# A mixture-of-experts and context kernel: the down weights of 14 of 16 experts go to ScalarE's DMA queue

## The chip, the cores and the metric

The kernel runs on one core of one Trainium2 chip. The metric is the device time of one execution in microseconds (us). Engines are written as in the profile: PE is TensorE's matmul, PEld its weight load, DVE is VectorE, ACT is ScalarE, POOL is GpSimd, SP is SyncE. "SPq" and "ACTq" are the two engines' programs where they issue DMAs; each has a hardware queue of its own, q1 for SP and q10 for ACT.

## What is computed

Two blocks in a row on 256 tokens of width 1024, all in 32-bit floats. The first block has two layers, each a mixer (retention and a gated recurrence) and then a mixture of 16 experts, which is where the change lies:

```python
affinity = jax.nn.softmax((xn @ w_router).astype(jnp.float32), axis=-1)
gate, idx = lax.top_k(jnp.swapaxes(affinity, 1, 2), cap)         # cap = 32 tokens per expert
xe = jax.vmap(lambda xb, ib: xb[ib])(xn, idx)
hid = (jax.nn.silu(jnp.einsum('becd,edf->becf', xe, w_gate))
       * jnp.einsum('becd,edf->becf', xe, w_up))
ye = jnp.einsum('becf,efd->becd', hid, w_down) * gate[..., None].astype(xn.dtype)
```

Each expert has three matrices of 1024 x 1024 (4 MB each) and sees 32 tokens. The second block is a pooling layer with an MLP and an attention layer with an MLP; it also carries 256 context tokens, whose own pooling and MLP do not depend on the first block. The kernel does that context work between the experts.

## The kernel before

Weights stream through a ring in SBUF of seven slots (tile `ring`) of 2 MB (four more slots exist only near the start of a layer's experts). A table written when the program is built gives each 2 MB item a slot and the item that must have been used before it. PE raises the counter `weights_used` when it has used an item; whoever loads the next item of that slot waits for that count.

An expert `e` has six items: 0 and 1 are the first halves of gate and up, 2 and 3 the second halves, 4 and 5 the two halves of down. This text calls 0 and 1 the first pair, 2 and 3 the second pair, and writes (15, 3) for item 3 of expert 15. In experts 3 and 6 to 13 of layer 0, and 3 to 10 and 13 of layer 1, a seventh item follows: weights of the context work.

PE's program (loop at L1151) runs per expert: gate and up as each pair lands (L939), the turn of the hidden rows (L954), down half by half (L974), then the context matmuls if this expert has any (L1069 and L1087 for its MLP, L1104 for keys and values). Every fourth expert also has the sums of a group (L996). ACT's part of an expert (loop at L1734) is the silu, which waits for both pairs, and the copy of the turned hidden rows, `hid_T`, with norms and copies for the context ahead of it in some experts, and a copy of the group's result `y_e` behind it in every fourth. ACT, DVE and POOL record their operations through a helper, so these all show L467.

All of these loads are issued by SP, in one program order (loop at L2920), each behind the wait for its slot:

```python
def load(name, sources, view):
    slot = items[name][0]
    if free_at[name]:
        sp.wait_ge(weights_used, free_at[name])
    for out_, src in zip(view(slot_of(slot)), sources):
        sp.dma_start(out_, src).then_inc(landed[slot], 16)       # L2816
...
for e in range(NEXP):
    for n in (2, 3, 0, 1, 4, 5) if e == 0 else range(6):
```

So per expert SP issues gate, up, gate, up, down, down, context. After expert 15 of layer 0 it goes on with the mixer's weights of layer 1; after expert 15 of layer 1 with `final_g`, a piece of `w_ada`, the pooling bands, `w_pool`, `pool_scale` and the first weights of the second block's MLP. A wait of SP on an early item holds up all later ones. ACT issued only small loads before: the context's `pool_scale` row (tile `ctx_gate_row`), 4 KB for each of 128 partitions, is one of them. An item of gate, up or down is 16 KB for each of 128 partitions.

Of the kernel before, what the change touches and what calls it, by code (L numbers as in the profile page):

```python
# [32 lines left out]
P = 128  # L33
# [8 lines left out]
NEXP = 16  # L42
# [75 lines left out]
def build_program(nc, x, cols, w_in, w_out, w_router, w_gate, w_up, w_down, final_g, ctx_x, w_ada,  # L118
# [185 lines left out]
    def S_(name):  # L304
        if name not in sems:
            sems[name] = es.enter_context(nc.semaphore(name))
        return sems[name]

    landed = [S_(f"landed{i}") for i in range(RING1 + 4)]
    weights_used = S_("weights_used")  # L310
# [16 lines left out]
    items, free_at, count = {}, {}, [0, [0] * (RING1 + 4), [0] * (RING1 + 4)]  # L327
# [11 lines left out]
    for layer in range(DEPTH):  # L339
        rounded_free.append(count[2][4:6])  # L340
        a, b, c, d = sorted(range(4), key=lambda slot: count[2][slot])
# [44 lines left out]
    def wait_landed(pe, name):  # L386

        slot, _, value = items[name]
        pe.wait_ge(landed[slot], value)
        return slot_of(slot)  # L390

    def slot_of(slot):

        if slot in (LATE, EARLY):
            return (late, early_late)[slot - LATE][:, :]
        return ring[:, slot, :] if slot < RING1 else extra[:, slot - RING1, :]
# [32 lines left out]
    def full(eng, name):  # L429

        bank, sem, value = where_is[name]
        eng.wait_ge(sem, value)
        return psum[bank]

    def freed(eng, name):

        eng.wait_ge(*read_by[name])

    def free(ins, name):

        ins.then_inc(bank_free[where_is[name][0]], 1)
# [12 lines left out]
    class InTurn:  # L454
# [25 lines left out]
        def free(self, _, name):  # L480

            self.then_inc(read_by[name][0], 1, read_by[name][1])
# [952 lines left out]
    def _(act):  # L1435
# [31 lines left out]
        def root_table():  # L1467
            step(f(spare[:, :], eps[:, :], ACT.Sqrt))
# [56 lines left out]
        for l in range(DEPTH):  # L1525
# [208 lines left out]
            for e in range(NEXP):  # L1734
                g, i = divmod(e, GROUP)
                ctx_step(e)
                ps = full(act, ("gu", l, e))
                f(silu_g[:, :], ps[:, 0:256], ACT.Silu).then_inc(S_("silu_g_ready"), 1)
                if e == NEXP - 1:
                    root_table()  # L1740
                for part in range(2):
                    if i == GROUP - 1:
                        name = ("gt", l, g, part)
                        ps = full(act, name)
                        free(f(GT[:, 2 * part:2 * part + 2, :],
                               ps[:, :].rearrange("p (a t) -> p a t", a=2), ACT.Copy), name)
                    if part == 0:
                        name = ("ht", l, e)
                        ps = full(act, name)
                        free(f(hidT[:, :, :], ps[:, 0:S].rearrange("p (a b) -> p a b", a=2),  # L1750
                               ACT.Copy), name)
                if i == GROUP - 1:
                    name = ("py", l, g, 0)
                    ps = full(act, name)
                    free(f(Y[:, 0:512], ps[:, :], ACT.Copy), name)
# [196 lines left out]
    def _(dve):  # L1952
# [110 lines left out]
        for l in range(DEPTH):  # L2063
# [217 lines left out]
            def marks_of(part):  # L2281

                _, first, end, _ = SPREADS[part]
                cols_ = slice(first * CAP, end * CAP)
                name = ("spread", l, part)
                ps = full(dve, name)
                for t in range(NT):
                    ins = ts(onehot[:, t, cols_], ps[:, cols_], K("token")[:, t:t + 1], None,
                             ALU.is_equal)
                    if t == 0:  # L2290
                        tick(ins)
                free(ins, name)
# [513 lines left out]
    def _(sp):  # L2806
# [20 lines left out]
        for l in range(DEPTH):  # L2827
            def early(name):


                what, owner, n = name
                if what == "mix":
                    kind = PROJECTIONS[n]
                    src = w_in[l, :, kind * 512:(kind + 1) * 512]
                else:
                    src = (w_ada if what == "ada" else w_out)[owner, :, n * 512:(n + 1) * 512]
                if name == ("mix", l, 0):
                    halves = src.rearrange("(a c p) n -> a p c n", a=2, p=P)
                    if free_at[name]:
                        sp.wait_ge(weights_used, free_at[name])  # L2840
                    whole = eight(slot_of(items[name][0]))[0]
                    sp.dma_start(whole[:, 0:4, :], halves[0]).then_inc(S_("first_landed"), 16)
                    sp.dma_start(whole[:, 4:8, :], halves[1]).then_inc(landed[items[name][0]], 16)
                else:
                    load(name, chunked(src), eight)
                if name == ("mix", 0, 0):
                    sp.dma_start(ident_all[:, P:], consts[:, P:]).then_inc(S_("tables"), 16)
                    sp.dma_start(AD[:, :, :].rearrange("p a b -> p (a b)")[:, 0:len(LEVELS) * P],
                                 masks).then_inc(S_("masks"), 16)
# [8 lines left out]
            def load_expert(e, n):  # L2858

                if e == 0 and n < 2:  # L2860
                    load(("moe", l, e, n), [w[l, 0, :, :].rearrange(
                        "(p a k) f -> a p (k f)", p=P, a=4)[n] for w in (w_gate, w_up)],
                         lambda s_: [s_[:, 0:SLOT // 2], s_[:, SLOT // 2:]])
                else:
                    load(("moe", l, e, n), [expert_source(e, n)], lambda s_: [s_])

            FIRST_OWN = next(n for n in range(6) if items[("moe", l, 0, n)][0] == RING1 - 1)
# [22 lines left out]
            def load_ctx(what):  # L2890

                if what == "pool":
                    load(("ctx", what), [w_pool.rearrange("g (k p) e -> p (g k) e", p=P)],
                         lambda s_: [s_[:, 0:2048].rearrange("p (c e) -> p c e", c=8)])
                elif what == "kv":
                    load(("ctx", what), chunked(w_qkv[:, 1024:1536]), eight)
                elif what % 2 == 0:
                    at_ = what // 2 * 512
                    load(("ctx", what), chunked(w_mlp_in[0, :, at_:at_ + 512]), eight)
                else:  # L2900
                    at_ = what // 2 * 512
                    load(("ctx", what), chunked(w_mlp_out[0, at_:at_ + 512, :]), four)
# [3 lines left out]
            def ctx_rows_and_bands():  # L2906

                sp.wait_ge(weights_used, items[("moe", l, 0, 3)][1] + 1)
                if l == 0:
                    sp.dma_start(cx[:, :, :], ctx_x.rearrange("(t p) d -> p t d", p=P)).then_inc(  # L2910
                        S_("ctx_landed"), 16)
                    sp.dma_start(cband[:, :, :, :].rearrange("p a b c -> p (a b c)"),
                                 bands).then_inc(S_("ctx_band_landed"), 16)
                else:
                    sp.wait_ge(S_("ctx_saved"), 32)
                    for what, signal, part in ((cx, "ctx_landed", 0), (cy, "ctx_y_landed", 1)):
                        sp.dma_start(what[:, :, :], saved[part].rearrange("(t p) d -> p t d", p=P)
                                     ).then_inc(S_(signal), 16)

            for e in range(NEXP):  # L2920
                for n in (2, 3, 0, 1, 4, 5) if e == 0 else range(6):
                    if (e, n) == (1, 2):
                        full(sp, ("logit", l, NT - 1))
                        load_expert(1, 4)
                    if (e, n) == (2, 1):
                        ctx_rows_and_bands()
                    if (e, n) not in ((0, FIRST_OWN), (0, 5), (1, 3), (1, 4)):
                        load_expert(e, n)
                    if (e, n) == (0, 3):
                        freed(sp, ("hgrn_o", l, NT - 1))  # L2930
                        sp.dma_start(wr[:, :, :], w_router[l].rearrange("(p c) e -> p c e", c=KC)
                                     ).then_inc(S_("router_landed"), 16)
                        load_expert(0, 5)
                        for piece in ADA_REST[l][2:]:
                            early(("ada", *piece))
                    if (e, n) == (0, 1):
                        load_expert(1, 3)
                if e in CTX_MID[l]:
                    load_ctx(CTX_MID[l][e])
# [151 lines left out]
```

## Time and profile before

| | before |
|---|---|
| median of 3 runs | 1961.66 us (1961.28 to 1964.45) |
| profiled execution, its own time | 1965.25 us |
| span of the profiled execution | 1963.5 us |
| PE busy | 1695.7 us (86%) |
| DVE busy | 790.7 us (40%) |
| ACT busy | 523.8 us (27%) |
| moved by q1 (SP) / q10 (ACT) | 626.88 MB / 0.84 MB |
| mean DMA rate over the span | 320 GB/s |

The profiled execution is 3.6 us above the median and lies 1.75 us above its own span. The two layers' experts run from about 215 to 706 us and from about 905 to 1413 us; the mixers lie before each, the second block after. A wait of an engine is read from the brackets at the end of a timeline row: how long the engine sat idle before it, and what ended that.

### The profile page before, as it was taken

How to read it: one execution, taken by the hardware profiler on the slowest of the kernel's cores; microseconds unless marked ns; L12 is line 12 of the kernel's file. 1: busy time of each engine (PE TensorE's matmuls, PEld its weight loads, DVE VectorE, ACT ScalarE, POOL GpSimd, SP SyncE). 2: the span in 40 equal slices, each digit the busy share in tenths (PEclk: the TensorE clock that was granted, in tenths of full speed). 3: DMA queues.
4: the chain of work that ended last, by engine and by line, in shares of the span. 5: the costliest groups of instructions: out<-in, count | busy, mean ns of one | idle time of the engine just before them, and what ended most of it. 6: DMA issues, size and time to landing. Idle time of an engine off the chain costs nothing.

```text
span 1963.5 us, 26105 instructions
## 1 busy us (share of the span) xinstructions
PE 1695.7 (86%) x10880; PEld 1128.7 (57%) x10880; DVE 790.7 (40%) x1203; ACT 523.8 (27%) x796; POOL 29.6 (2%) x27
## 2 busy tenths in 40 slices
PE   7999877689788679998878887967579999899998
PEld 6877433245354259776343543522269995448897
DVE  6595312011111054964111111120167776647776
ACT  5633112100000047242110000031254343444342
POOL 0000000000000000000000000000030000000000
PEclk9999789789999889998989899998989999999999
DMA  9479999999999995579999999999955464315541
GB/s 356 159 271 342 427 429 423 425 423 422 422 425 421 428 392 192 215 279 417 427 423 421 426 422 421 426 428 423 406 188 186 174 226 159 129 45 202 182 178 57
DMA packets 125937, 629.11 MB, mean 320 GB/s; under 512 B 5136, under 2 KB 7824, under 8 KB 100368
## 3 DMA queue, kind: packets, MB, share of 16 engines
q1 hardware_dynamic: 125264, 626.88, 79.5%
q8 instruction: 73, 1.20, 0.2%
q10 hardware_dynamic: 576, 0.84, 0.1%
q14 instruction: 24, 0.20, 0.0%
HBM read 624.56 MB, written 3.15 MB: 320 GB/s over the span
## 4 chain that ended last, share of the span: by engine, by line
PE 56%; DMA 33%; DVE 4%; ACT 4%; SPq 2%; issue 1%; POOL 0%; DVEq 0%; ACTq 0%; POOLq 0%
DMA ring<-in_w_up 14%; PE bank L559 9%; PE bank L560 9%; PE bank L561 9%; DMA ring<-in_w_mlp_in 8%; DMA ring<-in_w_mlp_out 5%; PE bank L1069 5%; DMA ring<-in_w_down 5%; PE bank L939 4%; PE bank L1087 4%; PE bank L1301 2%; PE bank L572 2%; PE bank L1418 1%; PE bank L974 1%; PE bank L715 1%; SPq L2961 1%
## 5 line engine op out<-in xcount | busy, mean ns | idle before, releaser
L939 PE MATMUL bank<-ring,xeT 128*32 128x512 f32 x1920 | 263.4, 696 | 107.0 <-DMA ring<-in_w_up 106.8
L939 PEld LDWEIGHTS bank<-ring,xeT 128*32 128x32 f32 x1920 | 68.0, 120 | 287.8 <-issue 287.3
L467 ACT ACTIVATE silu_g<-bank 128x256 f32<-128x256 f32 x32 | 12.3, 384 | 695.8 <-PE bank L939 695.8
L467 DVE TENSOR_TENSOR hid_e<-silu_g,bank 128x256 f32<-128x256 f32 x32 | 13.5, 421 | 371.6 <-ACT silu_g L467 371.6
L2523 DVE TENSOR_TENSOR w_low<-ring,w_high 128x1024 fp32r<-128x1024 f32 x128 | 152.9, 1237 | 17.4 <-ACT w_high L1815 10.8
L1815 ACT ACTIVATE w_high<-ring 128x1024 fp32r<-128x1024 f32 x128 | 126.4, 1050 | 91.0 <-PE bank L561 85.0
L559 PE MATMUL bank<-x_high,w_high 128*128 128x256 f32 x512 | 145.2, 284 | 4.7 <-DVE x_low L467 2.3
L1069 PE MATMUL bank<-ctx_xT,ring 128*128 128x256 f32 x512 | 122.1, 403 | 26.4 <-DMA ring<-in_w_mlp_in 26.4
L560 PE MATMUL bank<-x_low,w_high 128*128 128x256 f32 x512 | 144.8, 283 | 0.0
L561 PE MATMUL bank<-x_high,w_low 128*128 128x256 f32 x512 | 144.7, 283 | 0.0
L1087 PE MATMUL bank<-ring,ctx_hid 128*128 128x512 f32 x256 | 125.9, 655 | 20.8 <-DMA ring<-in_w_mlp_out 20.8
L974 PE MATMUL bank<-ring,hid_T 128*32 128x256 f32 x1920 | 117.8, 390 | 27.9 <-DMA ring<-in_w_down 20.1
L1069 PEld LDWEIGHTS bank<-ctx_xT,ring 128*128 128x128 f32 x512 | 103.2, 203 | 45.9 <-DMA ring<-in_w_mlp_in 30.3
L559 PE MATMUL bank<-w_high,xs_high 128*128 128x512 f32 x256 | 105.9, 414 | 4.9 <-DVE xT_low L467 4.1
L467 DVE TENSOR_TENSOR w_low<-ring,w_high 128x2048 fp32r<-128x2048 f32 x44 | 100.9, 2292 | 19.6 <-ACT w_high L467 15.4
L1087 PEld LDWEIGHTS bank<-ring,ctx_hid 128*128 128x128 f32 x256 | 53.0, 210 | 91.8 <-issue 66.3
L974 PEld LDWEIGHTS bank<-ring,hid_T 128*32 128x32 f32 x1920 | 58.3, 111 | 77.9 <-DMA ring<-in_w_down 29.9
L560 PE MATMUL bank<-w_low,xs_high 128*128 128x512 f32 x256 | 102.5, 400 | 0.0
L561 PE MATMUL bank<-w_high,xT_low 128*128 128x512 f32 x256 | 102.3, 400 | 0.0
L559 PE MATMUL bank<-w_high,hid_high 128*128 128x512 f32 x256 | 101.0, 395 | 0.0
L561 PE MATMUL bank<-w_high,hid_low 128*128 128x512 f32 x256 | 101.0, 394 | 0.0
L560 PE MATMUL bank<-w_low,hid_high 128*128 128x512 f32 x256 | 100.9, 394 | 0.0
(273 smaller groups left out, 2606.0 us busy)
## 6 DMA issues: line engine op xcount, KB each, us to landing
ring<-in_w_down SPq DMA_DIRECT2D x60, 2048.0 KB, 30.4
ring<-in_w_up SPq DMA_DIRECT2D x60, 2048.0 KB, 24.4
ring<-in_w_gate SPq DMA_DIRECT2D x60, 2048.0 KB, 21.8
ring<-in_w_ada SPq DMA_DIRECT2D x24, 2048.0 KB, 9.5
ring<-in_w_mlp_in SPq DMA_DIRECT2D x24, 2048.0 KB, 8.7
ring<-in_w_mlp_out SPq DMA_DIRECT2D x24, 2048.0 KB, 8.3
ring<-in_w_in SPq DMA_DIRECT2D x16, 2048.0 KB, 9.5
ring<-in_w_out SPq DMA_DIRECT2D x4, 2048.0 KB, 7.8
```

What stands on the lines that cost most here:

```text
L467: self.ins, self.mine = op(*args, **kw), "none"
L559: mm(ps, lh, rh, start=first, stop=False, skip_group_check=True)
L560: mm(ps, lh, rl, start=False, stop=False, skip_group_check=True)
L561: return mm(ps, ll, rh, start=False, stop=last, skip_group_check=True)
L572: ins = mm(ps[32 * g:32 * g + 32, :], cT[:, 2 * g + k, :], w[:, 2 * g + k, :], start=k == 0, stop=k == 1)
L939: ins = mm(ps[32 * j:32 * j + 32, :], xeT[:, g % 2, c, i * CAP:(i + 1) * CAP], w[:, :, k, j, :, :], start=c == 0, stop=c == KC - 1, skip_g ...
L974: ins = mm(banks[q // 2][rows_, at_:at_ + 256], hidT[:, j, 32 * block:32 * block + 32], w[:, c, 256 * q:256 * (q + 1)], start=(n, c) == (0 ...
L1069: ins = mm(ps[:, (j % 2) * S:(j % 2 + 1) * S], w[:, c, j * P:(j + 1) * P], cxT[:, c, :], start=c == 0, stop=c == KC - 1)
L1087: ins = mm(ps[:, :], chid[:, c, t * P:(t + 1) * P], w[:, c, half * 512:(half + 1) * 512], start=c == 0, stop=c == 3)
L1301: ins = mm(ps[:, :], xT2[:, c, t * P:(t + 1) * P], w[:, c, :], start=c == 0, stop=c == KC - 1)
L1815: raw(w_high[:, n % 2, quarter(q)], ring[:, slot, quarter(q)], ACT.Copy).then_inc(S_("w_high_ready"), 1)
L2523: nc.vector.tensor_tensor(w_low[:, slot, quarter(q)], ring[:, slot, quarter(q)], w_high[:, n % 2, quarter(q)].bitcast(F32), ALU.subtract). ...
```

## The change

ACT's expert loop gets two DMA issues after the copy of `hid_T`, and SP's loop leaves these items out. The slots, the counts waited for and the tensors loaded stay as they were.

```diff
                         free(f(hidT[:, :, :], ps[:, 0:S].rearrange("p (a b) -> p a b", a=2),
                                ACT.Copy), name)
+                if 0 < e < NEXP - 1:
+                    for n in (4, 5):
+                        it = ("moe", l, e + 1, n)
+                        act.wait_ge(weights_used, free_at[it])
+                        act.dma_start(slot_of(items[it][0]),
+                                      w_down[l, e + 1, :, :].rearrange(
+                                          "(p a k) d -> a p (k d)", p=P, a=2)[n - 4]
+                                      ).then_inc(landed[items[it][0]], 16)
                 if i == GROUP - 1:
...
-                    if (e, n) not in ((0, FIRST_OWN), (0, 5), (1, 3), (1, 4)):
+                    if (e, n) not in ((0, FIRST_OWN), (0, 5), (1, 3), (1, 4)) and not (
+                            e > 1 and n > 3):
                         load_expert(e, n)
```

ACT therefore issues the down weights of expert `e + 1` while it is at expert `e`, for `e` from 1 to 14: two issues for each of 14 experts in each of 2 layers, 56 in all.

On SP, the end of layer 0's experts (13 from its second pair on, 14, 15, then the mixer's weights `in_w_in` of layer 1), before:

```order
L2816 DMA ring<-in_w_gate 128x4096 [waits weights_used]
L2816 DMA ring<-in_w_up 128x4096 [waits weights_used]
L2816 DMA ring<-in_w_down 128x4096 [waits weights_used] x2
L2816 DMA ring<-in_w_gate 128x4096 [waits weights_used]
L2816 DMA ring<-in_w_up 128x4096 [waits weights_used]
L2816 DMA ring<-in_w_gate 128x4096 [waits weights_used]
L2816 DMA ring<-in_w_up 128x4096 [waits weights_used]
L2816 DMA ring<-in_w_down 128x4096 [waits weights_used] x2
L2842 DMA ring<-in_w_in 128x4x512 [waits weights_used]
```

These rows are expert 14's second pair and down, expert 15's six items, and the first half of the mixer's first weights. The same place in the changed program:

```order
L2824 DMA ring<-in_w_gate 128x4096 [waits weights_used]
L2824 DMA ring<-in_w_up 128x4096 [waits weights_used]
L2824 DMA ring<-in_w_gate 128x4096 [waits weights_used]
L2824 DMA ring<-in_w_up 128x4096 [waits weights_used]
L2824 DMA ring<-in_w_gate 128x4096 [waits weights_used]
L2824 DMA ring<-in_w_up 128x4096 [waits weights_used]
L2850 DMA ring<-in_w_in 128x4x512 [waits weights_used]
```

Expert 15's second pair is now the last of that layer's expert items on SP, and the mixer's weights follow it directly.

On ACT, the experts 13, 14 and 15 of layer 0 in the changed program (before, the same rows stood without the two DMA rows):

```order
L467 ACTIVATE silu_g<-bank 128x256 [waits bank_free3,weights_used]
L467 ACTIVATE hid_T<-bank 128x256 [waits silu_g_ready,bank_full3]
L1756 DMA ring<-in_w_down 128x4096 [waits weights_used] x2
L467 ACTIVATE silu_g<-bank 128x256 [waits bank_free3,weights_used]
L467 ACTIVATE hid_T<-bank 128x256 [waits silu_g_ready,bank_full3]
L1756 DMA ring<-in_w_down 128x4096 [waits weights_used] x2
L467 ACTIVATE silu_g<-bank 128x256 [waits bank_free3,weights_used]
L467 ACT_TABLE_LOAD
```

The two down loads of expert 14 now stand behind ACT's last copy of expert 13, and those of expert 15 behind that of expert 14.

## Rows read from the trace of the kernel before

**Rows 1.** The page, span in 40 equal slices: DMA's busy share in tenths, and rate.
```profile
DMA  9479999999999995579999999999955464315541
GB/s 356 159 271 342 427 429 423 425 423 422 422 425 421 428 392 192 215 279 417 427 423 421 426 422 421 426 428 423 406 188 186 174 226 159 129 45 202 182 178 57
```

**Rows 2.** Windows, both expert stretches: length, engines' busy us, PEclk, DMA share, GB/s.
```profile
215.00:700.00 485.00, 381.85 (x2700) 192.42 (x2700) 68.06 (x115) 39.46 (x73) 2.11 (x2) 0.90 1.01 424
905.00:1411.50 506.50, 399.18 (x2799) 199.04 (x2798) 77.78 (x146) 54.50 (x101) 2.10 (x2) 0.91 1.01 424
```

**Rows 3.** The page, chain of waits that ended last, by engine and by line.
```profile
PE 56%; DMA 33%; DVE 4%; ACT 4%; SPq 2%; issue 1%; POOL 0%; DVEq 0%; ACTq 0%; POOLq 0%
DMA ring<-in_w_up 14%; PE bank L559 9%; PE bank L560 9%; PE bank L561 9%; DMA ring<-in_w_mlp_in 8%; DMA ring<-in_w_mlp_out 5%; PE bank L1069 5%; DMA ring<-in_w_down 5%; PE bank L939 4%; PE bank L1087 4%; PE bank L1301 2%; PE bank L572 2%; PE bank L1418 1%; PE bank L974 1%; PE bank L715 1%; SPq L2961 1%
```

**Rows 4.** Timeline of layer 0's experts 14 and 15: start, us, engine, operation, idle before.
```profile
664.42 3.87 PE L939 MATMUL bank<-ring,xeT 128*32 128x512 f32 x32 [0.71 <-DMA ring<-in_w_up]
...
668.35 0.38 ACT L467 ACTIVATE silu_g<-bank 128x256 f32<-128x256 f32 x1 [33.18 <-PE bank L939]
...
669.78 0.38 ACT L467 ACTIVATE hid_T<-bank 128x256 f32<-128x256 f32 x1 [1.05 <-PE bank L954]
...
674.14 1.93 PE L974 MATMUL bank<-ring,hid_T 128*32 128x256 f32 x32 [1.99 <-DMA ring<-in_w_down]
...
684.02 6.56 PE L939 MATMUL bank<-ring,xeT 128*32 128x512 f32 x32 [7.94 <-DMA ring<-in_w_up]
...
693.85 5.17 PE L939 MATMUL bank<-ring,xeT 128*32 128x512 f32 x32 [3.27 <-DMA ring<-in_w_up]
...
702.20 3.66 PE L974 MATMUL bank<-ring,hid_T 128*32 128x256 f32 x64 [1.29 <-ACT hid_T L467]
```

**Rows 5.** DMA issues: count, KB each, median us from issue to landing.
```profile
ring<-in_w_down SPq DMA_DIRECT2D x60, 2048.0 KB, 30.4
...
out<-x SPq DMA_DIRECT2D x2, 512.0 KB, 2.6
ctx_gate_row<-in_pool_scale ACTq DMA_DIRECT2D x1, 512.0 KB, 10.2
```

**Rows 6.** Window of 10.2 us from ACT's issue of the `pool_scale` load.
```profile
283.40:293.60 10.20, 3.54 (x32) 0.86 (x28) 0.00 (x0) 0.42 (x1) 1.67 (x1) 0.85 1.02 432
```

**Rows 7.** Tile `ctx_gate_row`, ACT's issue: ns min/median/max.
```profile
L1691 ACTq DMA_DIRECT2D ctx_gate_row<-in_pool_scale x1: 335/335/335, 283.4 to 283.4; - x1
```

**Rows 8.** Windows, three L939 groups of experts 15; last: PEclk, DMA share, GB/s.
```profile
684.02:690.58 6.56, 6.56 (x32) 1.51 (x32) 0.00 (x0) 0.00 (x0) 0.00 (x0) 0.55 1.01 425
...
693.85:699.02 5.17, 5.17 (x33) 1.34 (x34) 0.00 (x0) 0.00 (x0) 0.00 (x0) 0.72 0.99 421
...
1401.73:1405.60 3.87, 3.87 (x33) 1.14 (x34) 0.00 (x0) 0.00 (x0) 0.00 (x0) 1.00 0.98 416
```

**Rows 9.** Timeline, end of layer 1's experts and start of the second block.
```profile
1401.73 3.88 PE L939 MATMUL bank<-ring,xeT 128*32 128x512 f32 x32 [3.86 <-DMA ring<-in_w_up]
...
1411.48 1.93 PE L974 MATMUL bank<-ring,hid_T 128*32 128x256 f32 x32 [0.77 <-DMA ring<-in_w_down]
...
1425.73 9.54 PE L1268 MATMUL bank<-band_sb,xs 128*128 128x256 f32 x32 [1.75 <-DVE xs L467]
...
1430.43 3.90 ACT L1815 ACTIVATE w_high<-ring 128x1024 fp32r<-128x1024 f32 x4 [6.03 <-DMA ring<-in_w_mlp_in]
...
1434.23 2.06 ACT L467 ACTIVATE diffT<-bank,mod_gain 128x256 f32<-128x256 f32 x4
...
1439.24 7.14 PE L1284 MATMUL bank<-ring,diffT 128*128 128x256 f32 x32 [2.26 <-DVE diffT L467]
```

**Rows 10.** Timeline, an expert with context work, and the longest context matmul group.
```profile
609.73 14.08 PE L1069 MATMUL bank<-ctx_xT,ring 128*128 128x256 f32 x64 [3.43 <-DMA ring<-in_w_mlp_in]
...
623.74 3.87 PE L939 MATMUL bank<-ring,xeT 128*32 128x512 f32 x32
...
1352.68 17.07 PE L1104 MATMUL bank<-ring,ctx_xT 128*128 128x512 f32 x32 [3.79 <-DMA ring<-in_w_qkv]
```

## The prediction

> **What bounds the kernel now.** I read the page's 40 slices first. In two stretches DMA shows 9 tenths or more and some 420 to 429 GB/s, slice after slice [rows 1]. The windows over these stretches, the two layers' experts, give a DMA share of 1.01 and 424 GB/s in both, over 485 and 506.5 us, while PE is busy for 382 and 399 us of them [rows 2]. So about half of the span is a stream of weights with no hole, and what PE does inside it is hidden. The chain of waits agrees where it names `ring<-in_w_up` as its largest DMA line [rows 3]. The timeline at the end of layer 0 then shows what the order of landing does: PE sits idle until up lands, for both pairs of expert 15 [rows 4], and its last matmuls with down come out of ACT's copy, not out of a DMA: the two down halves landed while PE, ACT and DVE worked on the second pair. That cover is what the change touches.
>
> One item is 2048 KB [rows 5], 2.097 MB, and takes 2.097/0.424 = **4.95 us** at the rate of [rows 2].
>
> **The issues themselves.** 56 DMA issues leave SP and come to ACT. ACT's issue of its `pool_scale` load took 0.335 us [rows 7], so 56 cost 18.8 us of ACT. ACT sits idle for 33 us before a silu [rows 4], so I cost this at nothing; uncovered it would be 0.67 us an expert. The added waits end when PE has used the second pair or a half of down, at most two times 1.93 us of down matmuls [rows 4] after `hid_T`. Queued behind them are `y_e`, which waits for the same matmuls, the context's norms and the next silu, far later: nothing. SP drops 56 issues, but its next gate waits for a later count of the same counter than the dropped down did, so it goes out no earlier: nothing.
>
> **The order of landing** is the real edit. Before, one queue delivers gate, up, gate, up, down, down. Now ACT issues both down loads of expert e+1 as soon as `hid_T` of expert e is copied, when SP's queue still holds most of the gate and up of e+1. In layer 0 the second pair of expert 14 starts at 664.42 and `hid_T` ends at 669.78 + 0.38 = 670.16 [rows 4]: 5.7 us, with an issue 6.1 us. SP has then moved 6.1 of the 4 x 4.95 = 19.8 us of gate and up; 13.7 us are left, and the two queues share the engines.
>
> How they share, the trace shows once. ACT's 512 KB took 10.2 us [rows 5] in a window at 432 GB/s [rows 6], 4.4 MB in all. By bytes that is a share of 0.52/4.4 = 0.12. But the row of a partition is 4 KB there and 16 KB on SP. If the queues take turns by rows, it is 128 of ACT's against (4.4 - 0.52)/0.0164 = 237 of SP's, 0.35; with 2.6 us taken off for what a store of 512 KB takes with little beside it [rows 5], 168 rows and 0.43. With share p the second pair of e+1 lands 6.1 + 13.7/(1 - p) us after that of e, but no later than all six items need, 29.7 us: 21.7 us at 0.12, 27.2 at 0.35, 29.7 from 0.42 on; before, 19.8. I take 0.43, since some fixed time must be in the 10.2 us, and keep 0.12 and 0.35 as bounds. So **the second pair lands last, 9.9 us later, with its down weights already there.** The Trainium skill, page "DMA: Bandwidth & Descriptors", section "Queues, rings and completion order", says that each DMA engine goes round the queues that have work, packet by packet. By it equal packets would share evenly, 0.5, which gives the same 9.9 us; the 10.2 us of ACT's load fit turns better than bytes.
>
> **Inside the stretch this costs nothing.** The bytes are the same, and the queues do not run dry. When (e, 3) lands, at least the first pair of the next expert is already issued, 9.9 us of transfers, and PE frees the second pair's slots after 3.87 to 6.56 us [rows 4]. PE's work in an expert with context, 2 x 3.87 + 2 x 1.93 + 14.08 [rows 4, 10] and some 2 us for the hidden rows, is 28 us of the 7 x 4.95 = 34.7 that its weights take.
>
> **At the end of layer 0 the cover is gone.** Before, the second pair of expert 15 started at 693.85 and the down matmuls at 702.20, 8.35 us later, as down was there by 693.7 + 9.9 = 703.6 for the second half. Now that pair starts at about 703.7, and the same 8.35 us and the down matmuls come after it: +9.9 us. Then the clock. PE, idle for 7.94 us before the first pair, ran it in 6.56 us at a granted clock of 0.55, close to the lower level of 1.2 GHz; after 3.27 us idle the second took 5.17 at 0.72 [rows 4, 8]. Now PE would idle some 10 us before the second pair, so I take 6.56: +1.4, bounds -1.3 (3.87, the full 2.4 GHz) and +2.6 (7.74, twice that). **Layer 0: +11.3 us.** The mixer that follows starts from these sums, and its loads are released by PE's uses, so it moves as a whole.
>
> **At the end of layer 1** the second pair started at 1401.73 and took 3.88 us at the full clock [rows 8, 9]; the last down half landed at about 1411.4, since PE waited 0.77 us for it. Now: +9.8 for the landing, +2.7 for the clock (6.56 against 3.88), -0.8 for that wait: 11.7 us. Part is absorbed. L1268, which follows from the experts' sums, ran 1425.73 to 1435.27, but the pooling matmuls L1284 began only at 1439.24: `w_high` waited for `w_mlp_in` until 1430.43, and `diffT` came behind it [rows 9]. These bytes land when they did. Moved by 11.7, L1268 ends at 1447.0; ACT's last two `diffT` (half of 2.06) and the 0.4 us before L1284 put that at 1448.4: **+9.2 us.**
>
> **The sum** is 0 + 11.3 + 9.2 = +20.5 us on the profiled execution's 1965.25. Against the median, 3.6 us below it, 1961.66 + 20.5 = **1982 us**.
>
> **Rivals.**
> - **The order hardly changes.** If ACT's queue gets the 0.12 by bytes, the second pair lands 1.9 us later; layer 0 gains some 2, layer 1 absorbs it: +2 us, 1964. For it stands only the byte count of one small load; against it that the same load fits turns. The skill's page "DMA: Bandwidth & Descriptors", section "Issuing engines are not separate DMA queues", says that issuing from several engines saves issue time only. By that rule, if nothing else followed, the time stays at 1962; the DMA share of 1.01 [rows 2] agrees that there is no rate to win. I give this 0.10.
> - **Two queues move more.** If the engines run faster with two queues to draw on, the stretch shrinks, and the result is faster. About 20 of each expert's 30 to 35 us would have both queues busy, 28 x 20 = 560 us. To win back 20.5 us the rate there must exceed 424 x 560/539.5 = 440 GB/s. The one window with both queues shows 432 [rows 6], which gives -10.4 us, 1972, still slower. At 445, 560 us become 533.6 and the sum is -5.9: 1956. Nothing read supports more than 432: 0.06.
> - **PE becomes the bound in experts with context.** PE now idles in one piece before each second pair and starts it slow. With 6.56 for both pairs, 17.07 for the context [rows 10], 3.9 and 2, it needs 36.1 us against 34.7: 1.4 us in each of 18 such experts (nine in each layer), +25 on top, 2007. Against it: the pair behind the context work ran in 3.87 us [rows 10]. It decides only when all of these are slow at once: 0.04.
>
> **How the numbers follow.** The forecast has 0.80. No change that can be told is within 0.2%, 3.9 us: that holds the first rival, 0.10. Faster is the second, 0.06. Slower is the forecast and the third, 0.84. Within the forecast: share 0.35 takes 2.5 us off each layer, the full clock 2.7 and 2.7, so 10 us remain, 1972; with 432 GB/s besides, some 1968 when the clock's part stays. Upwards: a rate 1% lower over 560 us is +5.6, the clock's upper bound +1.2 in each layer: 1990. The range 1968 to 1991 leaves out the first two rivals, the third, and little of the forecast, about 0.2.
>
> **What would show it.** q10 carries 56 x 2.1 = 117 MB more, q1 as much less. In the stretches DMA stays at 1.01 and 424 GB/s. Gate and up take longer from issue to landing, and PE waits for `in_w_up` before every second pair but hardly ever for `in_w_down`. At the ends, the second pair of expert 15 comes right when the down half landed before, and nothing but its own chain stands between it and the sums. The prediction is wrong if down still lands behind up, if the windows show less than 1.00 or another rate by over 1%, or if ACT's silu comes late.

## The result, and the profile after

The changed kernel takes **1983.72 us** (median of 4 runs, 1983.56 to 1983.94) beside 1962.97 us for the kernel before on the same chip (4 runs, 1961.28 to 1964.45): **+20.75 us, a ratio of 1.0103, 95% interval 1.009 to 1.0115**. The forecast was 1982, slower, with a range of 1968 to 1991. Below, "+x us" of an experiment is the difference of the medians on its chip, with the interval of the ratio turned into us in brackets.

The page of the changed kernel: the slices, the queues (packets, MB, share of the engines' time), the chain, two groups of matmuls, the issues (median us to landing).

```profile
DMA  9479999999999985679999999999945554315541
GB/s 352 169 256 358 428 416 415 425 424 423 421 426 420 411 342 183 242 276 418 428 413 421 427 421 423 424 400 417 408 160 174 205 214 170 128 40 196 189 173 60
...
q1 hardware_dynamic: 117200, 509.44, 64.8%
q10 hardware_dynamic: 8640, 118.28, 14.1%
...
PE 50%; DMA 40%; ACT 4%; DVE 4%; issue 1%; SPq 0%; POOL 0%; DVEq 0%; ACTq 0%; POOLq 0%
...
L939 PE MATMUL bank<-ring,xeT 128*32 128x512 f32 x1920 | 290.5, 756 | 212.0 <-DMA ring<-in_w_up 212.0
...
L974 PE MATMUL bank<-ring,hid_T 128*32 128x256 f32 x1920 | 111.6, 384 | 7.5 <-ACT hid_T L467 7.3
...
ring<-in_w_up SPq DMA_DIRECT2D x60, 2048.0 KB, 22.5
ring<-in_w_gate SPq DMA_DIRECT2D x60, 2048.0 KB, 18.2
ring<-in_w_down ACTq DMA_DIRECT2D x56, 2048.0 KB, 16.7
```

117.4 MB have moved from q1 to q10. PE now waits for up alone: 212.0 us before L939, and its down matmuls L974 wait for ACT's copy. In [rows 3] DMA was 33% of the chain, now it is 40%. In the rate of the stretches single slices have dropped (415, 411, 413 and 400 among them, where [rows 1] has nothing under 421 inside them). Gate and up have not become slower from issue to landing, as the forecast's signs had it: 18.2 and 22.5 us here, 21.8 and 24.4 us on the page of the kernel before. The end of layer 0's experts, in the timeline (start, us, engine, operation, idle before); [rows 4] has the same place before:

```profile
676.89 5.87 PE L939 MATMUL bank<-ring,xeT 128*32 128x512 f32 x32 [5.67 <-DMA ring<-in_w_up]
...
684.26 2.76 ACTq L1756 DMA_DIRECT2D ring<-in_w_down  x2
...
688.17 3.85 PE L939 MATMUL bank<-ring,xeT 128*32 128x512 f32 x32
...
705.04 5.48 PE L939 MATMUL bank<-ring,xeT 128*32 128x512 f32 x32 [13.02 <-DMA ring<-in_w_up]
...
713.70 3.66 PE L974 MATMUL bank<-ring,hid_T 128*32 128x256 f32 x64 [1.28 <-ACT hid_T L467]
...
718.36 3.88 PE L996 MATMUL bank<-y_e,gate_T 128*128 128x256 f32 x16 [1.00 <-ACT y_e L467]
```

The first pair of expert 15 waits for no DMA; the second starts at 705.04, where it started at 693.85 in [rows 4], after 13.02 us of idle PE. Down is there by then: its 64 matmuls run in one piece behind `hid_T`. The end of layer 1, to be held against [rows 9]:

```profile
1405.75 3.87 PE L939 MATMUL bank<-ring,xeT 128*32 128x512 f32 x32
...
1421.95 5.42 PE L939 MATMUL bank<-ring,xeT 128*32 128x512 f32 x32 [12.33 <-DMA ring<-in_w_up]
...
1430.56 3.66 PE L974 MATMUL bank<-ring,hid_T 128*32 128x256 f32 x64 [1.28 <-ACT hid_T L467]
1435.21 3.88 PE L996 MATMUL bank<-y_e,gate_T 128*128 128x256 f32 x16 [1.00 <-ACT y_e L467]
1437.08 4.81 POOL L467 TENSOR_TENSOR ring<-ring,gate_rows 128x1024 f32<-128x1024 f32 x2 [474.74 <-DMA gate_rows<-in_pool_scale]
...
1440.15 2.82 DVE L467 SCALAR_TENSOR_TENSOR x<-h,rinv,final_g_row 128x1024 f32<-128x1024 f32 x1
...
1443.27 1.28 DVE L467 SCALAR_TENSOR_TENSOR x<-h,rinv,final_g_row 128x1024 f32<-128x1024 f32 x1
...
1447.98 9.46 PE L1268 MATMUL bank<-band_sb,xs 128*128 128x256 f32 x32 [1.43 <-DVE xs L467]
...
1458.99 7.07 PE L1284 MATMUL bank<-ring,diffT 128*128 128x256 f32 x32
```

### The profile page after: what moved, and what is told of

Read it like the earlier page. It is cut to its first block, busy times and chain, and to the rows that moved or that the text cites. A ratio compares the mean times of both kernels' runs of the same rounds, so it can differ in the third digit from the quotient of the medians.

```text
span 1982.1 us, 26105 instructions
## 1 busy us (share of the span) xinstructions
PE 1682.4 (85%) x10880; PEld 1117.8 (56%) x10880; DVE 794.4 (40%) x1203; ACT 523.6 (26%) x796; POOL 30.4 (2%) x27
## 4 chain that ended last, share of the span: by engine, by line
PE 50%; DMA 40%; ACT 4%; DVE 4%; issue 1%; SPq 0%; POOL 0%; DVEq 0%; ACTq 0%; POOLq 0%
DMA ring<-in_w_up 39%; PE bank L559 9%; PE bank L561 9%; PE bank L560 9%; PE bank L939 9%; PE bank L1301 2%; PE bank L572 2%; PE bank L1418 1%; PE bank L715 1%; DVE w_low L467 1%; DMA ring<-in_w_ada 1%; ACT w_high L467 1%; PE bank L974 1%; PE bank L1389 1%; ACT hgrn_f L467 1%
## 5 line engine op out<-in xcount | busy, mean ns | idle before, releaser
L939 PE MATMUL bank<-ring,xeT 128*32 128x512 f32 x1920 | 290.5, 756 | 212.0 <-DMA ring<-in_w_up 212.0
L939 PEld LDWEIGHTS bank<-ring,xeT 128*32 128x32 f32 x1920 | 71.8, 130 | 415.5 <-issue 414.8
L974 PE MATMUL bank<-ring,hid_T 128*32 128x256 f32 x1920 | 111.6, 384 | 7.5 <-ACT hid_T L467 7.3
L1069 PE MATMUL bank<-ctx_xT,ring 128*128 128x256 f32 x512 | 112.6, 381 | 0.0
L1087 PE MATMUL bank<-ring,ctx_hid 128*128 128x512 f32 x256 | 112.0, 595 | 0.0
L1069 PEld LDWEIGHTS bank<-ctx_xT,ring 128*128 128x128 f32 x512 | 96.6, 190 | 16.1 <-issue 3.3
L559 PEld LDWEIGHTS bank<-x_high,w_high 128*128 128x128 f32 x512 | 97.1, 190 | 5.9 <-issue 3.5
L560 PEld LDWEIGHTS bank<-x_low,w_high 128*128 128x128 f32 x512 | 97.1, 190 | 0.3
## 6 DMA issues: line engine op xcount, KB each, us to landing
ring<-in_w_up SPq DMA_DIRECT2D x60, 2048.0 KB, 22.5
ring<-in_w_gate SPq DMA_DIRECT2D x60, 2048.0 KB, 18.2
```

Source lines behind the costliest of these rows:

```text
L559: mm(ps, lh, rh, start=first, stop=False, skip_group_check=True)
L560: mm(ps, lh, rl, start=False, stop=False, skip_group_check=True)
L939: ins = mm(ps[32 * j:32 * j + 32, :], xeT[:, g % 2, c, i * CAP:(i + 1) * CAP], w[:, :, k, j, :, :], start=c == 0, stop=c == KC - 1, skip_g ...
L974: ins = mm(banks[q // 2][rows_, at_:at_ + 256], hidT[:, j, 32 * block:32 * block + 32], w[:, c, 256 * q:256 * (q + 1)], start=(n, c) == (0 ...
L1069: ins = mm(ps[:, (j % 2) * S:(j % 2 + 1) * S], w[:, c, j * P:(j + 1) * P], cxT[:, c, :], start=c == 0, stop=c == KC - 1)
L1087: ins = mm(ps[:, :], chid[:, c, t * P:(t + 1) * P], w[:, c, half * 512:(half + 1) * 512], start=c == 0, stop=c == 3)
```

## The experiments

Three questions: is it the order of landing at the two ends, what do the other 26 experts cost, and how do two queues share the engines. Differences are against the kernel before; diffs are against the changed kernel where nothing else is said, and `...` marks lines left out.

**Expert 15's down back on SP, the rest as in the change.**

```diff
-                if 0 < e < NEXP - 1:
+                if 0 < e < NEXP - 2:
...
-                            e > 1 and n > 3):
+                            1 < e < NEXP - 1 and n > 3):
```

> Expert 15's down goes back to SP in both layers; ACT still issues the down of experts 2 to 14. Theory A (order of landing: only the last expert of a layer pays, since its second pair lands last and its chain is exposed): the two tails are as before, so nearly all of the +20.75 us goes; what may stay is what the DMA engines lose inside the stretches, where the after trace shows some slices of 1 us with a share of 0.3 to 0.7 (between experts 2 and 3, and 11 and 12 of layer 1); from these I expect +5 us on the kernel before, between +2 and +8. Rival B (the second queue, its waits and issues cost something at every expert): 52 of 56 issues remain, so 52/56 of 20.75 = +19 us.

Measured: 1969.26 us, +4.9 by the medians, +6.5 by the ratio (+3.7 to +9.0). With 52 of the 56 loads still on ACT, two thirds to three quarters of the loss are gone.

**Only expert 15's down on ACT.**

```diff
-                if 0 < e < NEXP - 1:
+                if e == NEXP - 2:
...
-                            e > 1 and n > 3):
+                            e == NEXP - 1 and n > 3):
```

> Only expert 15's down (4 of 56 loads) is issued by ACT, all else by SP as before. Theory A: both tails as in the changed kernel, without the holes elsewhere: +9.9 and about 1.5 (hole between experts 14 and 15) and 0.3 of clock at the end of layer 0, -2.7 in the mixer of layer 1 if what the after trace regains there belongs to the late tail, +8.7 at the end of layer 1: +17.7 us, between +14 and +21. Rival B: 4/56 of 20.75 = +1.5 us.

Measured: 1982.23 us, +17.9 (+15.3 to +20.6). Four loads of 56 make nearly all of it.

**No second queue: SP loads expert 15's down ahead of its pairs.** ACT's part of the change is taken out, and SP's loop gets another order for one expert:

```diff
-                for n in (2, 3, 0, 1, 4, 5) if e == 0 else range(6):
+                for n in ((2, 3, 0, 1, 4, 5) if e == 0 else
+                          (4, 5, 0, 1, 2, 3) if e == NEXP - 1 else range(6)):
```

> One queue only: SP issues all, but for expert 15 in the order down, down, gate, up, gate, up. ACT issues nothing new. Theory A: the second pair of expert 15 lands last with one queue as well, 9.9 us later than before, so about as e2_only_last, +17 us (+13 to +21). Rival B: no second queue, no cost: 0 us (within 2).

Measured: 1981.62 us, +17.3 (+13.9 to +19.1). The loss needs no second queue. It is the order: the two items with the longest chain behind them land last.

**The other way round: expert 15's second pair on ACT, down on SP.**

```diff
-                if 0 < e < NEXP - 1:
-                    for n in (4, 5):
+                if e == NEXP - 2:
+                    for n in (2, 3):
...
-                                      w_down[l, e + 1, :, :].rearrange(
-                                          "(p a k) d -> a p (k d)", p=P, a=2)[n - 4]
+                                      (w_gate, w_up)[n - 2][l, e + 1, :, :].rearrange(
+                                          "(p a k) f -> a p (k f)", p=P, a=2)[1]
...
-                            e > 1 and n > 3):
+                            e == NEXP - 1 and n in (2, 3)):
```

> Expert 15's second pair (gate and up) is issued by ACT behind hid_T of expert 14, its down by SP as before. Theory A: the queue is used at the same place and as much as in e2_only_last, but now the pair lands early and down last, so the tail is not longer than before: 0 us, between -2 and +3 (a hole or a late down of expert 14 may cost a little; a gain of up to 0.3 us in layer 0, where before the chain from the pair to the last down matmul is 0.3 us longer than the landing of down). A rival that blames the use of ACT's queue near the tail, or ACT's waits there: as e2_only_last, some +17 us.

Measured: 1972.56 us, +8.2 (+4.9 to +9.6): a miss for the theory, and too little for the rival. The timeline of layer 0 tells why:

```profile
694.03 9.07 PE L939 MATMUL bank<-ring,xeT 128*32 128x512 f32 x64 [17.12 <-DMA ring<-in_w_up]
...
706.27 3.66 PE L974 MATMUL bank<-ring,hid_T 128*32 128x256 f32 x64 [1.28 <-ACT hid_T L467]
```

The second pair comes when it did before [rows 4], but SP's first pair, which shares the engines with it, comes no earlier. So 64 matmuls stand in one piece between the landing and down: 12.24 us from the start of the group to down, where [rows 4] gives 702.20 - 693.85 = 8.35. That is 3.9 us more in layer 0. In layer 1 it is 13.27 us, where the two executions with the old order that stand below have 7.05 and 9.68. A shared stretch delays what was ahead in the other queue; I had counted only what it brings forward.

**The two ends one at a time.**

```diff
-                if 0 < e < NEXP - 1:
+                if e == NEXP - 2 and l == 0:
...
-                            e > 1 and n > 3):
+                            e == NEXP - 1 and l == 0 and n > 3):
```

> Expert 15's down is on ACT's queue in layer 0 alone; all else as before. Theory (the second pair lands 9.9 us later, and the mixer starts from these sums and moves as a whole): +10 us, 8.5 to 11.5, the prediction's +11.3 with the clock's part as the changed kernel's trace shows it. Rival (the mixer, whose loads ran on meanwhile, gives back the 2.55 us by which it was shorter in the changed kernel's trace): +7.5. Layer 1 and what follows stay as before.

With `l == 1` in both places:

> Expert 15's down is on ACT's queue in layer 1 alone; all else as before. Theory (the landing moves by 9.8 us, the clock adds some 1.5, and 2 to 3 us are absorbed ahead of the pooling matmuls by loads that land when they did): +8.5 us, 7 to 10. Rival (nothing is absorbed, as in the changed kernel's trace, where that part was only 1.05 us shorter): +10.5. Together with the kernel that does this in layer 0 alone it should give the +17.9 us of both.

Measured: 1974.69 us, +10.2 (+7.5 to +12.6), and 1972.33 us, +7.9 (+5.1 to +10.2). The sum, 18.1, is the 17.9 of both together. Layer 0's end is the theory's +10; the rival's +7.5, the mixer giving something back, lies at the very edge of the interval, and the mixers in the table below can't tell them apart. Of layer 1's end a part is absorbed, as the theory has it.

**ACT only waits.** All loads are on SP; ACT keeps the waits. Against the kernel before:

```diff
+                if 0 < e < NEXP - 1:
+                    for n in (4, 5):
+                        act.wait_ge(weights_used, free_at["moe", l, e + 1, n])
```

> All loads stay on SP as in the kernel before; ACT only takes the two waits of each expert, with no issue behind them. Theory (ACT has time to spare, the landing order alone costs): 0 us, -1.5 to +1.5, against the kernel before. Rival (ACT's waits hold up its silu or its norms and so PE): some of the +4.9 us that the kernel with expert 15's down back on SP still showed, +2.5 to +5. The stretches from the first L939 of a layer's experts to its last L996 stay at 488 to 490 and 492 us by the theory.

Measured: 1962.49 us beside 1964.69, -2.2 (-2.4 to +1.2): nothing that can be told. Its trace has the order of loads of the kernel before and serves as a second execution of it. That was needed, since the starts in the timelines differ from one execution to the next. From them (first L894 of a layer, first L996 of its last group, L1284, end of the span):

| profiled execution | layer 0's experts | mixer | layer 1's experts | to L1284 | rest |
|---|---|---|---|---|---|
| before | 488.32 | 215.79 | 491.76 | 24.83 | 524.26 |
| ACT only waits | 490.33 | 213.64 | 492.73 | 23.11 | 523.35 |
| changed | 501.14 | 213.24 | 503.61 | 23.78 | 523.11 |
| expert 15 alone, both layers | 499.53 | 213.25 | 502.97 | 21.79 | 523.19 |
| expert 15 alone, layer 0 | 499.88 | 213.28 | 493.36 | 23.01 | 523.09 |
| expert 15 alone, layer 1 | 490.64 | 215.09 | 500.51 | 21.83 | 523.12 |
| all but expert 15 | 489.93 | 213.48 | 493.33 | 24.80 | 525.58 |

The first two rows differ by up to 2.15 us in a column with the same order of work, and by 2.98 us over the two expert stretches together. The mixer's 2.55 us between before and changed are of that kind, and so is the time of a second pair, in the timeline of the kernel that only waits (second pairs of the two experts 15):

```profile
693.51 6.20 PE L939 MATMUL bank<-ring,xeT 128*32 128x512 f32 x32 [3.80 <-DMA ring<-in_w_up]
...
1399.70 6.37 PE L939 MATMUL bank<-ring,xeT 128*32 128x512 f32 x32 [3.63 <-DMA ring<-in_w_up]
```

They stand where 5.17 and 3.88 us stand in [rows 4, 9].

**The other experts, in two halves.** First those with context work:

```diff
-                if 0 < e < NEXP - 1:
+                if (5, 2)[l] < e < (13, 10)[l]:
...
-                            e > 1 and n > 3):
+                            (6, 3)[l] < e <= (13, 10)[l] and n > 3):
```

> ACT issues down only for experts 7 to 13 of layer 0 and 4 to 10 of layer 1, experts with context work, where a context item lies between the down of one expert and the second pair of the next; 14 of the 28 experts. Theory (the +4.9 us that the kernel with expert 15's down back on SP still showed come from the places where SP has too few loads in flight as a second pair lands, so that the queues run dry): 0 us, -1 to +2, and no one-microsecond slice of the stretches with a DMA share under 0.75. Rival (a second queue costs a little at every expert): 14 of 26 parts of 4.9 us, +2.6 us, and a rate lower than 424 GB/s all along the runs of experts that ACT serves.

Measured: 1966.98 us, +2.3 by the medians, +3.5 by the ratio (+1.8 to +5.3). The theory's 0 falls, and so does its list of places: the windows of 1 us in this kernel's layer 1 have dry ones among the context experts (length, engines' busy us, PEclk, DMA share, GB/s).

```profile
1037.00:1038.00 1.00, 0.77 (x2) 0.00 (x0) 0.97 (x2) 0.19 (x1) 0.00 (x0) 1.00 0.48 172
1282.00:1283.00 1.00, 1.00 (x16) 0.28 (x12) 0.00 (x0) 0.99 (x2) 0.00 (x0) 1.00 0.58 246
```

The rival that every expert costs alike has the time right, +2.6 us, but not the sign: layer 0, with seven of the fourteen experts, had no slice under 0.75 and took 490.28 us, as with waits only; layer 1 took 494.36. This execution was the fastest of 11, so it need not show what the median pays. Then the 12 others:

```diff
-                if 0 < e < NEXP - 1:
+                if 0 < e < NEXP - 2 and not (5, 2)[l] < e < (13, 10)[l]:
...
-                            e > 1 and n > 3):
+                            1 < e < NEXP - 1 and not (6, 3)[l] < e <= (13, 10)[l] and n > 3):
```

> ACT issues down for the 12 experts that the kernel of the context experts left to SP, but not for expert 15: 2 to 6 and 14 of layer 0, 2, 3 and 11 to 14 of layer 1. The two kernels together are the one with expert 15's down back on SP, which took 4.9 us more than the kernel before; the one of the context experts took 3.5 us. If the costs add up: +1.4 us, 0 to +3, with slices of a low DMA share at the places that the changed kernel showed outside the context experts (about 280 and 682 us). If every expert on ACT costs alike: 12 of 26 parts of 4.9, +2.3 us, with no such slices. If all of the 4.9 us lies with the context experts: 0.

Measured: 1968.92 us, +4.5 by the medians, +6.5 by the ratio (+4.1 to +8.8), above all three forecasts. The halves come to more than the +4.9 of both together, but the intervals of 2 to 5, 4 to 9 and 4 to 9 don't contradict a sum. Each half was profiled a second time:

> The kernel of the context experts once more, for a second profiled execution: the first was the fastest of 11 (1963.98 us against a median of 1966.98). If the 3.5 us lie in the expert stretches, an execution near the median shows slices of low DMA share worth some 3 us and stretches longer by as much (from the first L939 group's gather to the sums, 490.3 and 492.7 us where ACT only waits). If the stretches stay within 1 us of these, the time lies elsewhere.

> The kernel of the other 12 experts once more, for a second profiled execution: the first was the fastest of 12 (1965.01 us against a median of 1968.92). The same question: slices of low DMA share worth some 4 us and stretches longer by as much in an execution near the median, or stretches that stay within 1 us of 490.3 and 492.7.

Measured, one execution each: 1964.81 us with stretches of 490.15 and 493.06, and 1967.96 us with 490.32 and 493.27; the kernel before took 1965.85 us on that chip. Against the kernel that only waits, the two stretches together are 0.2 and 0.5 us longer here and were 1.6 and 1.0 us longer in the first executions. Against the trace of the kernel before, all four are 3.1 to 4.6 us longer. The second block took 525.1 and 525.5 us here, and 523.2 in both first executions: 2 us come and go there, behind all the edits. Inconclusive: the medians of these kernels are some us up, and whether the stretches hold that depends on which execution with the old order stands beside them.

**How the queues share.** Expert 15's down goes out on ACT when its second pair has landed, against SP's next loads:

```diff
+                if e == NEXP - 1:
+                    act.wait_ge(landed[items["moe", l, e, 3][0]], items["moe", l, e, 3][2])
+                    for n in (4, 5):
...
-                if 0 < e < NEXP - 1:
-                    for n in (4, 5):
...
-                            e > 1 and n > 3):
+                            e == NEXP - 1 and n > 3):
```

> Only expert 15's down is on ACT's queue, and ACT issues it when expert 15's second pair has landed; SP's queue goes straight on with the loads that come next, whose rows are shorter (2 KB in layer 0). This asks how two queues share the engines when one has 16 KB rows and the other shorter ones. If they take turns by rows, ACT's down gets most of the rate in layer 0 and lands 1 to 3 us later than before: 0 to +6 us in all, +3 the likeliest. If they share evenly by bytes, down lands 8 to 10 us later in each layer: some +15 to +18 us, less what the second block absorbs.

Measured: 1978.85 us, +14.2 (+12.6 to +17.7). The time is near what an even share would give, less what the second block absorbs, but the queues did not share evenly. Layer 0 of this kernel, from 693.5 to 697 us, from 699.8 to 705, from 705 to 708 and from 708 to 710.6 (packets, MB, share of the engines' time):

```profile
q1 hardware_dynamic: 675, 1.36, 105.6%
...
q10 hardware_dynamic: 135, 1.95, 88.5%
q1 hardware_dynamic: 139, 0.27, 13.8%
...
q10 hardware_dynamic: 73, 1.20, 94.0%
q1 hardware_dynamic: 69, 0.14, 11.8%
...
q1 hardware_dynamic: 411, 0.84, 85.9%
q10 hardware_dynamic: 18, 0.03, 3.3%
```

SP's packets are 2 KB here and ACT's rows 16 KB. SP's queue had work all the while: its loads issued at 689.94 and 690.35 us landed 24.5 and 29.7 us later. As long as both queues have work their packets alternate, 139 against 135 and 69 against 73, so SP gets an eighth of the time and ACT nearly all the rest; layer 1 shows the same (131 against 134 packets, 11.2% and 91.3%, from 1414 to 1419 us). So the theory's turns by rows are what the trace shows, and its +3 us missed for another reason. One thing it left out is the start: ACT issues down at 693.50 us, and its first packets come at 697.2; until then SP's queue has the engines to itself. The second half lands at 710.6 us, where PE had both halves at 703.02 with waits only. From the first L894 to the last L996 the layers take 497.52 and 499.57 us, 7.2 and 6.8 more than where ACT only waits, 14.0 together. The start is 3.7 us of layer 0's 7.2; the rest was not taken apart.

One caution on such counts: a window from 705 to 710.6 us has 480 packets against 91 and nearly equal times, 46.2% and 51.9%. It mixes a part with turns and a part in which ACT's load is through, and looks like an even share that never was.

In the changed kernel both queues move rows of 16 KB. Its queues right after the issue at 684.26, from 684.3 to 689, and then from 689 to 695:

```profile
q1 hardware_dynamic: 100, 1.59, 79.9%
q10 hardware_dynamic: 16, 0.26, 13.1%
...
q10 hardware_dynamic: 85, 1.39, 55.0%
q1 hardware_dynamic: 86, 1.15, 45.2%
```

ACT's first packets come at 687.9, 3.7 us after the issue; from then on the packets alternate, and with rows alike that is half of the time each.

## Why the prediction was right, point by point

**The issues.** Right. ACT's 56 issues took 334 ns in the median, and waits alone changed nothing that can be told.

**The order of landing.** Right, and shown: the order alone, on SP, costs 17.3 us, and the four loads of the two experts 15 cost 17.9. The reason I gave, turns by rows, is right too: 85 packets against 86 with rows alike, 135 against 139 where they were 16 KB and 2 KB. The Trainium skill's rule of turns, packet by packet (page "DMA: Bandwidth & Descriptors", section "Queues, rings and completion order"), fits both counts. The share was not 0.43 all along, though, but nothing for some 3.6 us and then half. In the prediction's sum that is 6.1 + 3.6 + 2 x 10.1 = 29.9 us, no other landing than its 29.7. The small load of [rows 6], from which I took 0.12 by bytes, 0.35 by rows and 0.43 with 2.6 us taken off, shows the same. The queues of the kernel before, from 283.4 to 288 and from 288 to 293.6:

```profile
q1 hardware_dynamic: 128, 1.84, 93.7%
q10 hardware_dynamic: 24, 0.10, 5.2%
...
q1 hardware_dynamic: 141, 2.05, 85.5%
q10 hardware_dynamic: 120, 0.43, 18.7%
```

Its first packets come at 287.05, 3.65 us after the issue at 283.4. From then on its 4 KB packets go nearly one for one with SP's, which are mostly of 16 KB: 120 against 141, for 18.7% and 85.5% of the time. The 2.6 us that I took off for the fixed time were too few, which is part of why 0.43 came out under one half.

**"Inside the stretch this costs nothing ... the queues do not run dry."** This step failed. The changed kernel moved 421 and 419 GB/s in the windows below, where [rows 2] has 424; layer 1's 419 is 1.2% less, over the 1% that the prediction named as a sign of being wrong. There are slices with over half of the engines' time idle:

```profile
215.00:704.00 489.00, 372.32 (x2657) 187.03 (x2656) 66.41 (x110) 37.68 (x70) 2.10 (x2) 0.87 1.00 421
914.00:1424.00 510.00, 386.19 (x2733) 189.54 (x2736) 77.29 (x145) 51.01 (x95) 2.10 (x2) 0.87 1.00 419
...
1293.00:1294.00 1.00, 1.00 (x16) 0.24 (x8) 0.00 (x0) 0.97 (x3) 0.00 (x0) 1.00 0.35 147
1294.00:1295.00 1.00, 0.85 (x8) 0.00 (x0) 0.00 (x0) 0.98 (x3) 0.00 (x0) 1.00 0.27 115
```

The timeline of that place, experts 10 and 11 of layer 1, shows how:

```profile
1263.38 6.15 PE L939 MATMUL bank<-ring,xeT 128*32 128x512 f32 x32 [8.10 <-DMA ring<-in_w_up]
...
1269.95 0.43 SPq L2824 DMA_DIRECT2D ring<-in_w_up  x1
...
1275.46 2.06 ACTq L1756 DMA_DIRECT2D ring<-in_w_down  x2
1277.05 14.00 PE L1087 MATMUL bank<-ring,ctx_hid 128*128 128x512 f32 x32
...
1290.98 3.87 PE L939 MATMUL bank<-ring,xeT 128*32 128x512 f32 x32
...
1294.92 0.33 SPq L2824 DMA_DIRECT2D ring<-in_w_gate  x1
```

When the second pair of 10 has landed at 1263.38, all of expert 10 is there, and only expert 11's six items are left to load: 6 x 4.95 = 29.7 us, up to 1293.1. SP's next load needs a slot of 11's first pair. PE uses that pair from 1290.98 on, behind 14.00 us of context matmuls, and SP issues at 1294.92. The engines run out at 1293. I had set 9.9 us of transfers against the 3.87 to 6.56 us in which PE frees the second pair's slots, and had not followed the ring to the next slot that it needs, the one behind the context work. The slices under 0.75 add up to 2.3 idle us in layer 0 (at about 280 and 682 us) and 3.3 in layer 1. In the traces the changed kernel's stretches are 1.6 and 0.6 us longer than with expert 15 alone in both layers, and 1.3 and 3.1 us longer than with it in one layer at a time: the idle time is shown, what it costs is not fixed by these traces. By the runs the part of the other experts is 20.75 - 17.9 = 2.9 us, on different chips; alone they cost +4.9.

**Layer 0, +11.3.** Measured +10.2 alone. The landing is right: against the kernel that only waits the second pair starts 9.24 us later, counted from L894 (703.19 - 217.78 against 693.51 - 217.34), 9.9 forecast; against the trace of the kernel before it is 10.1. The clock's +1.4 is not borne out: that pair took 5.17, 6.20 and 5.29 us in three executions with the old order in layer 0 (before, waits only, layer 1 alone), and 5.48, 5.45 and 6.64 us with the new one (changed, expert 15 alone in both layers, in layer 0). Nor does the idle time before it set its time, as I had assumed: 5.48 us came after 13.02 us idle, 6.20 after 3.80. **That the mixer moves as a whole** fits: 213.28 us, where the executions with the old order had 213.64 and 215.79.

**Layer 1, +9.2.** Measured +7.9 alone. The landing moved by 8.84 us (1410.17 - 922.94 against 1399.70 - 921.31; 9.8 forecast), by 8.15 against the trace of the kernel before. The clock's +2.7 is not borne out: the 3.88 us of [rows 9] were one execution's luck. That pair took 6.37 and 6.57 us in two others with the old order in layer 1 (waits only, layer 0 alone), and 5.42, 6.26 and 5.45 us with the new one. Absorbed were 3.0 or 1.3 us, by which of the two executions with the old order one takes (24.83 and 23.11 us from L996 to L1284, 21.83 with the new), where 11.7 - 9.2 = 2.5 were forecast: right within what they differ. In the changed kernel it is less, 23.78 where expert 15 alone in both layers has 21.79: POOL's product ran beside DVE's first `x`, which took 2.82 us there and 1.28 the second time, and that makes 1.5 of the 2.0 us.

**The sum.** +20.5 forecast, +20.75 measured, and this is partly luck: the two ends, forecast at 20.5, gave 18, and the experts between them, forecast at 0, gave the other 3. The rivals failed as expected: the changed kernel's stretches ran at 421 and 419 GB/s, PE waits for up before the second pair of every expert from 2 on, and expert 15's second pair in layer 0 started 11 us later, not 2.

**Still open.** What the 26 other experts cost on ACT's queue is 4.9 us by the medians and 6.5 by the ratio. The profiles of the kernels without expert 15 show 0.2 to 1.6 us more in the stretches than the execution that only waits, and 3.1 to 4.6 more than that of the kernel before. Dry slices are shown; how much of the cost they make is not. Why gate and up land sooner after their issue was not looked into. No version tried is faster than the kernel before: its last down half lands about when the work on the last pair ends [rows 4, 9], so another order there has little left to give.

## What to carry to other kernels

Where one queue carries all the weights, its order is part of the design. Before moving loads to a second queue write down what lands last at each end of a stretch and how long the work behind that item is; here four loads of 56, with no byte added, cost 18 us. Follow the ring to the next slot that every queue waits for, through the longest work that PE has in between, or the engines can run dry there, as they did here. Count how two queues share the engines only where both have work all the while. And don't read a term of a sum from one execution's clock: a second trace of the same order moved such groups from 3.88 to 6.37 us.

## What the runs showed of the hardware

- A queue that joins a busy one starts late: in five cases its first packets came 3.4 to 3.7 us after the issue (issues at 684.26 and 1401.14 us in the changed kernel, 693.50 and 1408.82 in the one that issues down after the landing, 283.4 in the kernel before).
- From then on the two queues take turns packet by packet, so the time goes by the packets' sizes: 85 against 86 packets, 55.0% and 45.2%, with rows alike; 135 against 139, 88.5% and 13.8%, with 16 KB against 2 KB.
- A DVE operation of 128 x 1024 numbers took 2.82 us beside POOL's product and 1.28 us without it, and 2.21 in the kernel that issues down after the landing. In both traces it ended 1.08 us after POOL's product did.
- The second block, from L1284 on, took 523.1 to 523.4 us in ten profiled executions, 524.3 in that of the kernel before and 525.1 to 525.6 in three, though no edit reaches it.
